# The decayed keys of a recurrence head turned by VectorE and GpSimd instead of TensorE

## The edit

The transposes on TensorE are gone. VectorE transposes each 32x32 block of `R` in place, over both directions and all 512 tokens in one instruction, as soon as the keys and its last split are done. GpSimd then copies, in sixteen instructions a head, each block row i and block column j to partition group j of `KD`: every copy has 32 partitions and 2x4x32 elements on each. TensorE waits for those copies ahead of the state products, and VectorE waits for them before it writes `R` for the next head. The two halves of `KD` are swapped in `arena`.

```diff
-        KD = (area(W1b + 1792, 4, P), area(W1b + 768, 4, P))
-        KDS = area(W1b + 768, 2, 2 * TOK)[:, :, 0:TOK]
-        KT_BANK = (6, 5)
+        KD = (area(W1b + 768, 4, P), area(W1b + 1792, 4, P))
+        KDS = area(W1b + 768, 2, 2 * TOK)[:, :, 0:TOK].rearrange("p d (t n) -> p d t n", n=P)
+        RS = R.rearrange("p d (t n) -> p d t n", n=P)
...
-            def k_turn(h):
-                pe.wait_ge(s_kdr, h * 2 + 2)
-                pe.wait_ge(s_st, h)
-                for d in range(2):
-                    for t in range(4):
-                        ins = nc.tensor.transpose(ps[:, KT_BANK[d], t * P:(t + 1) * P], R[:, d, t * P:(t + 1) * P], ident)
-                ins.then_inc(s_kT, 1)
-
             def state_scores(h):
                 pe.wait_ge(s_kd, h)
+                pe.wait_ge(s_st, h)
...
                 for p in range(8):
                     chunk(p)
-                    if p == 6 and h:
-                        k_turn(h)
...
+        @block.gpsimd
+        def _(pool):
+            for h in range(1, HEADS + 1):
+                pool.wait_ge(s_kb, h)
+                for i in range(4):
+                    for j in range(4):
+                        f, n = slice(32 * i, 32 * (i + 1)), slice(32 * j, 32 * (j + 1))
+                        ins = nc.gpsimd.tensor_copy(KDS[n, :, :, f], RS[f, :, :, n])
+                ins.then_inc(s_kd, 1)
...
                 def denominators():
 
+                    if h > 1:
+                        dve.wait_ge(s_kd, h - 1)
...
-                def k_move():
-                    dve.wait_ge(s_kT, h)
-                    nc.vector.tensor_copy(KDS, ps[:, 5:7, :]).then_inc(s_kd, 1)
+                def k_turn():
+                    dve.wait_ge(s_kdr, h * 2 + 2)
+                    nc.vector.transpose(R.rearrange("p d n -> p (d n)"), R.rearrange("p d n -> p (d n)")).then_inc(s_kb, 1)
...
                 split(7)
-                k_move()
+                k_turn()
```

More of the change, by code:

```diff
@@ L482, in first_block_and_hybrid @@
         s_f, s_ln, s_b, s_ex, s_kdr = sem("forget_ready"), sem("log_forget"), sem("decay_summed"), sem("decay_exp"), sem("keys_ready")
-        s_v, s_kT, s_kd = sem("v_ready"), sem("k_turned"), sem("k_moved")
+        s_v, s_kb, s_kd = sem("v_ready"), sem("key_blocks_turned"), sem("keys_turned")
         s_ds, s_st, s_scp, s_sc, s_ss = sem("state_steps"), sem("states_ready"), sem("scores"), sem("scores_masked"), sem("scores_summed")
```

## The program it belongs to

```python
def chunk_state_scan(kc, vc, bc, s0, keep_starts):
    b_last = bc[:, :, -1]
    k_dec = kc * jnp.exp(b_last[:, :, None] - bc)          # the decayed keys
    ds = jnp.einsum('bnchk,bnchv->bnhkv', k_dec, vc)       # sums over the tokens c
    decay = jnp.exp(b_last)
    def step(s, inp):
        d, dsn = inp
        return d[..., None] * s + dsn, (s if keep_starts else None)
    s_fin, starts = lax.scan(step, s0, (jnp.moveaxis(decay, 1, 0), jnp.moveaxis(ds, 1, 0)))
    return s_fin, starts

def hgrn2_chunk_scan(q, k, v, logf, s0):
    ...
    inter = jnp.einsum('bnchk,bnhkv->bnchv', q_dec, starts)
    scores = jnp.where(mask, jnp.einsum('bnchk,bnshk->bnhcs', q_dec, k_inv), 0.0)
    intra = jnp.einsum('bnhcs,bnshv->bnchv', scores, vc)
```

## The kernel as it stood

| | |
|---|---|
| time, median of 3 runs | 2535.49 us (2532.17 to 2537.75) |
| profiled execution: own time | 2531.34 us |
| profiled execution: span | 2529.5 us |
| TensorE matmuls busy | 2484.5 us (98%) |
| VectorE busy | 1655.3 us (65%) |
| ScalarE busy | 1130.8 us (45%) |
| GpSimd busy | 0.2 us (0%) |
| chain that ended last | PE 94%, ACT 2%, DMA 2%, DVE 1% |
| eight transposes of a head, line 1696 | 128 matmuls in all, 272 ns each, overlapping |

### Profiler output for the unedited kernel

How to read it: one execution, slowest core, us unless ns; L and a number is a source line. 1 busy time by engine, 2 the same in 40 slices (tenths; PEclk the granted TensorE clock), 3 DMA queues, 4 the chain that set the end, 5 groups by cost and what they waited for, 6 DMA issues and landing times.

```text
span 2529.5 us, 33166 instructions
## 1 busy us (share of the span) xinstructions
PE 2484.5 (98%) x13035; PEld 2048.8 (81%) x13035; DVE 1655.3 (65%) x2432; ACT 1130.8 (45%) x1942; POOL 0.2 (0%) x4
## 2 busy tenths in 40 slices
PE   5999999999999999999999999999999999999998
PEld 2678788888887888888888888888888888988887
DVE  2378689788945467666664566566567657656674
ACT  3422122223225545343453457456454746555563
POOL 0000000000000000000000000000000000000000
PEclk8999999999999999999999999999999999999999
DMA  9955466556634334534532344666534466644563
GB/s 371 364 178 172 138 191 213 184 177 206 249 134 145 101 96 157 171 99 163 165 108 83 93 141 165 218 217 186 183 134 167 167 233 195 191 160 141 167 217 133
DMA packets 356611, 440.88 MB, mean 174 GB/s; under 512 B 25390, under 2 KB 223848, under 8 KB 354536
## 3 DMA queue, kind: packets, MB, share of 16 engines
q1 hardware_dynamic: 348224, 414.25, 50.1%
q10 hardware_dynamic: 8232, 24.52, 2.6%
HBM read 430.29 MB, written 8.41 MB: 173 GB/s over the span
## 4 chain that ended last, share of the span: by engine, by line
PE 94%; ACT 2%; DMA 2%; DVE 1%; issue 0%; ACTq 0%; DVEq 0%; SPq 0%
PE ps L1342 16%; PE ps L1344 15%; PE ps L1343 15%; PE ps L1339 13%; PE ps L1340 13%; PE ps L1341 13%; DMA raw<-in_ada_w_dram 1%; PE ps L1363 1%; PE ps L2012 1%; PE ps L2020 1%; PE ps L1705 1%; PE ps L1734 1%; PE ps L1696 1%; PE ps L1709 1%; PE ps L1476 1%; PE ps L2038 0%
## 5 line engine op out<-in xcount | busy, mean ns | idle before, releaser
L2113 DVE TENSOR_TENSOR wl<-raw,wh 128x1024 fp32r<-128x1024 f32 (+2 forms) x614 | 695.4, 1152 | 391.2 <-ACT wh L697 387.1
L697 ACT ACTIVATE wh<-raw 128x1024 fp32r<-128x1024 f32 (+2 forms) x614 | 602.3, 1001 | 689.6 <-PE ps L1341 299.5
L1342 PE MATMUL ps<-wh,hTh 128*128 128x512 f32 (+1 forms) x1808 | 710.0, 393 | 3.8 <-DVE wl L2113 3.1
L1344 PE MATMUL ps<-wh,hTl 128*128 128x512 f32 (+1 forms) x1808 | 699.1, 387 | 0.0
L1343 PE MATMUL ps<-wl,hTh 128*128 128x512 f32 (+1 forms) x1808 | 698.2, 386 | 0.0
L1339 PE MATMUL ps<-hTh,wh 128*128 128x512 f32 (+1 forms) x1552 | 576.9, 372 | 0.9 <-ACT acc L969 0.7
L1340 PE MATMUL ps<-hTl,wh 128*128 128x512 f32 (+1 forms) x1552 | 573.1, 369 | 0.0
L1341 PE MATMUL ps<-hTh,wl 128*128 128x512 f32 (+1 forms) x1552 | 570.9, 368 | 0.0
L1342 PEld LDWEIGHTS ps<-wh,hTh 128*128 128x128 f32 x1808 | 339.9, 188 | 73.8 <-DVE wl L2113 4.2
L1344 PEld LDWEIGHTS ps<-wh,hTl 128*128 128x128 f32 x1808 | 339.7, 188 | 68.7
L1343 PEld LDWEIGHTS ps<-wl,hTh 128*128 128x128 f32 x1808 | 340.2, 188 | 63.7
(11 more groups left out here) (323 smaller groups left out, 1889.8 us busy)
## 6 DMA issues: line engine op xcount, KB each, us to landing
raw<-in_ada_w_dram SPq DMA_DIRECT2D x96, 1024.0 KB, 5.8
raw<-in_w_in_dram SPq DMA_DIRECT2D x88, 1024.0 KB, 5.1
raw<-in_ev_w_in_dram SPq DMA_DIRECT2D x192, 256.0 KB, 4.1
raw<-in_od_w_in_dram SPq DMA_DIRECT2D x384, 128.0 KB, 2.4
raw<-in_od_w_in_dram SPq DMA_DIRECT2D x32, 1024.0 KB, 5.0
raw<-in_w_out_dram SPq DMA_DIRECT2D x32, 1024.0 KB, 5.0
raw<-in_ev_w_out_dram SPq DMA_DIRECT2D x16, 1024.0 KB, 5.0
raw<-in_od_w_out_dram SPq DMA_DIRECT2D x16, 1024.0 KB, 5.0
```

The source lines that it names most:

```text
L697: nc.scalar.activation(wh[:, ch.spl, part], raw[:, ch.raw, part], ACT.Copy).then_inc(s_hi, 1)
L1342: nc.tensor.matmul(out, x_h, w_h, start=first, stop=False, skip_group_check=True)
L1344: return nc.tensor.matmul(out, x_l, w_h, start=False, stop=last, skip_group_check=True)
L2113: nc.vector.tensor_tensor(wl[:, ch.spl, part], raw[:, ch.raw, part], wh[:, ch.spl, part].bitcast(F32), ALU.subtract).then_inc(s_lo, 1)
```

## On the chip

Slower: a run takes 1.4% more time than it did.

The changed kernel takes 2569.84 us (median of 4 runs, 2567.84 to 2571.93) against 2533.83 us for the kernel before: ratio 1.0139, 95% interval [1.0125, 1.0152], so 36 us slower. The profiled execution spans 2568.4 us with a mean granted TensorE clock of 0.987 (before: 2529.5 us, 0.995).

A forecast was written before the change was run, and what follows sets the result against it. The prediction took TensorE to bound the stage: 13.6 us saved by removing the transposes, less a 2 us stall in the last head, gives -11.6 us and 2524 us, range 2519 to 2585.

The forecast's parts named there:

- What the transposes are worth: On TensorE, removing a head's eight transposes gives back about 0.85 us, 13.6 us over sixteen heads.
- VectorE's in-place transpose: On VectorE, transposing 1024 columns in place costs 1.24 us and takes the place of a copy of 1.23 us.
- The slack: GpSimd has 5.6 us, from 1113.4 to 1119.0, for sixteen copies before the state products; about 3 us in the last head.
- A copy of 0.33 us: Each 32x256 GpSimd copy takes 0.33 us, 5.3 us a head; only the last head stalls, by 2 us.
- the point where gain and loss meet: Gain from the removed transposes and loss from TensorE's stalls meet near 0.43 us a GpSimd copy.
- The forecast's own other side: GpSimd copies of 0.6 us, 9.6 us a head, stall TensorE 40 us against 13.6, giving 2561 us; slower had 0.40.

## Looking back

### Why the prediction was wrong

**The main cause.** The sixteen GpSimd copies of a head take 7.6 to 10.6 us, where the forecast had 5.3, and end after TensorE has come to the state products. In nine heads TensorE waits, 35 us in all (the longest 7.8 us), and behind eight of these waits the granted clock is lower, which makes up nearly all of another 15.7 us. The removed transposes give back 14 us. Together that is +37 us, against 36 us measured. With four copies in place of sixteen, all else as changed, the kernel took 2522.2 us against 2533.3 before and 2569.8 changed: the length of the sixteen copies is the whole loss.

**Where the miss lies.** The forecast of 2524 us was 46 us too low. Copies that are longer even by themselves make some 16 us of it: with VectorE idle beside them the kernel took 2540.4 us. The other 29 us come from VectorE working beside them. TensorE's lower clock, which the forecast didn't have, is some 15 us of the 46 and lies within both parts.

**What the transposes are worth: right.** The forecast took 0.85 us a head from TensorE's timeline, 13.6 us in all. The traces show the projections 0.88 us a head shorter, and the kernel with a quarter of the copies was 11.1 us faster, with one wait of 1.7 us left in it.

**VectorE's in-place transpose: right.** It takes 1.24 us, as the forecast read from an existing transpose of the same shape. The kernel with a quarter of the copies has this transpose too and is faster than the one before, so it cost TensorE nothing that shows.

**The slack: right.** The forecast gave the copies 5.6 us, from the end of the transpose to the state products, in the seven tightest heads apart from the last, and about 3 us in the last. With VectorE idle beside them, 6.93 us of copies left a wait of 1.31 us in exactly those seven, and of 4.2 us in the last.

**A copy of 0.33 us: the first step that failed.** It was interpolated between a memset of 0.10 us and a VectorE pass of 0.42 us over 256 columns. By itself a copy takes 0.394 us and the next one starts 0.43 us after it, so sixteen take 6.93 us and not 5.3. About 0.22 us of that is there at any size, as far as two sizes show: copies of 128 elements still came 0.33 us apart. At 0.43 us, which the forecast itself named as the point where gain and loss meet, the gain is gone. The kernel that kept VectorE idle, and so had little but this term, took 2540.4 us, 0.2% over the kernel before. GPSIMD Engine Reference, section 3.1, of the Trainium skill gives 1.8 cycles an element at 1.2 GHz at best, an estimated 0.38 us for this copy. The duration of 0.394 us agrees, but the split does not: the two sizes show 0.84 ns an element, about one cycle at that clock, and a fixed part. The same section also gives 1.03 cycles an element for short loop bodies, and the measured slope agrees with that; which of the two figures is meant for a copy, no run here shows.

**VectorE beside GpSimd: the step that cost most, left out.** The forecast took the copies for independent of VectorE. But VectorE's first two splits of the next block run right beside them, and a copy that starts beside a split lasts until about 0.26 us after that split has ended, 1.03 us or more in place of 0.394. The sixteen take 8.2 us in plain heads and 10.0 to 10.6 us where more VectorE work follows; single copies last up to 1.39 us. With VectorE waiting until the copies are done, every copy lasts 0.386 to 0.400 us, and the kernel gains 29.4 us (2569.8 to 2540.4), some 12 us of it as clock. SBUF — State Buffer, "Who interferes with whom", of the Trainium skill says that a VectorE instruction with two SBUF inputs contends with a GpSimd instruction that reads SBUF; these traces agree, with 8.21 against 6.93 us. That two inputs are needed for it is not shown: a copy that started beside VectorE's one-input multiplication by a scalar took 0.76 us and ended 0.25 us after it.

**TensorE's clock: left out.** The products behind eight of the waits took 5.4 to 6.8 us where they had taken 3.78, at a granted clock of 0.68 of full speed in the stretch read, so partly at 1.2 in place of 2.4 GHz. Filling the waits with matmuls whose results nobody reads, with the copies as long as ever, brought the clock back to 1.00, the products to 3.88 us and the time to 2555.1 us: 14.7 us for the clock alone.

**The forecast's own other side** named longer copies and gave 2561 us for 0.6 us each, 40 us of waits. The waits came out at 35 us, for copies 0.52 to 0.68 us apart on average in the nine heads that waited. What carried the time beyond 2561 us was the clock, which that sum hadn't in it either.

### What to carry to other kernels

Moving work off a saturated engine pays only if the replacement fits the slack with the other engines running as they will run. Sixteen small GpSimd copies cost 0.43 us each here with VectorE idle, half of it fixed, and those that started beside a split of VectorE lasted 1.02 to 1.39 us in place of 0.39. Where no row shows the cost of an instruction, its range should reach up to such figures. A wait of some microseconds on TensorE can cost more than itself: here 35 us of waits brought 16 us of slower products behind them.

### What was not expected of the hardware

- The clock did not follow the length of the wait. It fell behind waits of 2.0 and 2.6 us (products 5.4 us), but after the 3.13 us of head 11 the products took 3.89 us, and in the run with four copies a wait of 1.7 us left them at 3.88. What decides it was not tried.
- The contention is lopsided: the two 768-column splits took 1.99 us beside the copies and 1.82 us before, while a copy beside them took 2.6 times as long, 1.03 in place of 0.394 us.
- A copy of 32 partitions took 0.394 us for 256 elements and 0.288 us for 128, so nearly half of the longer one's time is not for its elements.
